# State mixer: where the 32 regrouping transfers of its inputs are issued

## The chip, the cores and the metric

The kernel runs on one core of one Trainium2 chip. The metric is the device time of one execution in microseconds (us); the median of several runs is compared. A profile is one further execution, recorded by the hardware profiler.

## The reference

A block of several layers on one sequence of 512 tokens of width 1024, all in float32: a pooling and gated-delta mixer with an MLP, a sparse-attention mixer, and last a state mixer (S5). The change is in the state mixer alone:

```python
u, z = jnp.split(h @ w_in, 2, axis=-1)
u = u.astype(f32).reshape(bsz, seq, G, C)          # 64 groups of 16 channels
...
bu_re = jnp.einsum('gpc,bkgc->bkgp', bb_re, u_c)   # input of the states
bu_im = jnp.einsum('gpc,bkgc->bkgp', bb_im, u_c)
...                                                # linear recurrence over time
y = jnp.einsum('gcp,bkgp->bkgc', cr32, xr) - jnp.einsum('gcp,bkgp->bkgc', ci32, xi)
...
y = jnp.moveaxis(y, 0, 1).reshape(bsz, seq, G, C) + d_skip.astype(f32) * u
y = jax.nn.gelu(y.reshape(bsz, seq, SSM_WIDTH)).astype(h.dtype)
ga, gb = jnp.split(y @ w_glu, 2, axis=-1)
y = ga * jax.nn.sigmoid(gb)
y = y * jax.nn.silu(z)
return y @ w_out
```

## The kernel before

**The weight stream.** Every linear layer takes its weights from one stream of 336 halves, each 128x512 float32 (256 KB). SyncE (SP) loads half n into place n modulo 4 of `raw` (lines 392 to 400), and waits before each load until GpSimd (POOL) has split half n-4 (`half_split`). POOL splits a half into a leading and a rest part, `wh` and `wl` (`split_weights`, lines 1557 and 1559), after half n-4 has been used by TensorE (`half_used`). TensorE (PE) makes a product of 128 rows as three matmuls (lines 418 to 420). So PE, POOL and SP follow one another around two rings of four places.

**The state mixer.** Its input layer ("sin") has 16 tiles of 512 tokens, two halves of the stream each: halves 256 to 287. `in_tile(n)` on PE makes tile n. Tiles 0 to 7 are u, tiles 8 to 15 are z. The states are worked on in four quarters q of 16 groups. For a quarter:

- VectorE (DVE) evicts u tiles 2q and 2q+1 (`evict_u`, line 2234).
- `store_u(q)` on ScalarE (ACT) writes them to DRAM (line 1462, 512 KB, semaphore `u_stored[q]`).
- `regroup_u(q)` reads them back in another order, as eight transfers of 64 KB, each onto 16 partitions (line 1469, `uc_in[q]`). In DRAM a run is 64 floats, 256 bytes, so one transfer is 256 such pieces.
- `chunk_inputs(q)` on PE (line 969) waits for all eight and for `load_b(q)`, and `chunk_states(q)` on DVE (lines 2252 to 2269) computes the recurrence.
- `chunk_outputs(q)` on PE (lines 988, 990) needs the states and `load_y(q)`. ACT evicts it (`evict_y`, line 1475), `turn_outputs(q)` transposes it on PE (line 1001), DVE adds the skip term (line 2278), and ACT applies the gelu.

ACT's DMA queue also issues the tables: `load_b` (line 1432, 1024 KB), `load_e` (lines 1435 and 1436, 512 and 256 KB) and `load_y` (lines 1439 and 1440, 2 x 1024 KB). Quarters 0 and 1 of b and e, and quarter 0 of y, are loaded before the stage; the others during it.

Each engine runs its program strictly in the order written. On PE the stretch that matters here is

```python
in_tile(7)
chunk_outputs(0)
in_tile(8)
turn_outputs(0)
chunk_inputs(2)
in_tile(9)
chunk_outputs(1)
in_tile(10)
turn_outputs(1)
chunk_inputs(3)
```

`turn_outputs(0)` waits for `evict_y(0)`, which on ACT stands behind `regroup_u(2)` and `load_y(1)`.

Of the kernel before, what the change touches and what calls it, by code (L numbers as in the profile page):

```python
# [41 lines left out]
SC = 16  # L42
SP = 64
FR = 8
# [8 lines left out]
def bases(counts):  # L53
    at, out = 0, {}
    for name, n in counts.items():
        out[name] = at
        at += n
    return out, at


SLOT0, NSLOT = bases(SLOTS)
# [20 lines left out]
def build(nc, A, scratch, out_dram):  # L82
# [6 lines left out]
    with ctx:  # L89
# [3 lines left out]
        def sem(name):  # L93
            return ctx.enter_context(nc.semaphore(name))
# [4 lines left out]
        def place(name, shape, dtype=f32, over=None, at=0):  # L99

            size = 4 * int(np.prod(shape[1:]))
            if over is None:
                start = plan[0]
                plan[0] += size + -size % 64
            else:
                start = PLACE[over] + at
            PLACE[name] = start
            return nc.alloc_sbuf_tensor_at(name, shape, dtype, offset=start)
# [10 lines left out]
        RING = 4  # L119
        raw = place("raw", [128, RING, 512])  # L120
# [26 lines left out]
        def view(t, at, *dims):  # L147
            n = int(np.prod(dims))
            v = t[:, at:at + n]
            if len(dims) == 2:  # L150
                return v.rearrange("p (a b) -> p a b", b=dims[1])
            if len(dims) == 3:
                return v.rearrange("p (a b c) -> p a b c", b=dims[1], c=dims[2])
            return v
# [82 lines left out]
        uc = view(bigA, 8192, SG, NC8)  # L237
# [55 lines left out]
        u_stored, uc_in = ([sem(f"u_{n}_{q}") for q in range(4)] for n in ("stored", "regrouped"))  # L293
# [11 lines left out]
        half_loaded = [sem(f"half{j}_loaded") for j in range(RING)]  # L305
        half_lead, half_split = sem("half_lead"), sem("half_split")
# [85 lines left out]
        @block.sync  # L392
        def _(sp):
            for j in range(RING):
                sp.dma_start(raw[:, j, :], A["wstream"][j]).then_inc(half_loaded[j], 16)
            with sp.Fori(1, 2 * NSLOT // RING) as m:
                for j in range(RING):

                    sp.wait_ge(half_split, m * RING + j - RING + 1)
                    sp.dma_start(raw[:, j, :], A["wstream"][m * RING + j]).then_inc(half_loaded[j], 16)  # L400


        @block.tensor
# [639 lines left out]
        def _(act):  # L1043
# [376 lines left out]
            for n in range(LAG, PAIRS + LAG + 1):  # L1420
                m = n - LAG - 1
# [29 lines left out]
            def evict_z(n):  # L1451
                act.wait_ge(half_used, 2 * SLOT0["sin"] + 2 * n + 2)
                act.wait_ge(tile_evicted, TILE0["sin"] + n)
                act.activation(szT[:, n - 8, :], ps[:, n % 2, :], ACT.Copy).then_inc(tile_evicted, 1)
# [5 lines left out]
            def store_u(q):  # L1460
                act.wait_ge(tile_evicted, TILE0["sin"] + 2 * q + 2)
                act.dma_start(scratch["u"][q].rearrange("h p f -> p h f"), suP[:, 2 * q:2 * q + 2, :]).then_inc(u_stored[q], 16)

            def regroup_u(q):

                act.wait_ge(u_stored[q], 16)
                by_frame = scratch["u"][q].rearrange("h (g c) (j n) -> j c (h g) n", c=SC, j=FR)
                for j in range(FR):
                    act.dma_start(uc[112 - 16 * j:128 - 16 * j, q * 16:q * 16 + 16, :], by_frame[j]).then_inc(uc_in[q], 16)

            def evict_y(q):
                act.wait_ge(y_mm, q + 1)
                if q:
                    act.wait_ge(y_turned, q)
                act.activation(y1.rearrange("p j (g c) -> p g j c", c=SC),
                               ps[:, 6:8, :].rearrange("p b (g j c) -> p (b g) j c", g=4, c=SC), ACT.Copy).then_inc(y_ev, 1)
# [7 lines left out]
                    act.activation(YH[:, 2 * q + half, :], xs[:, half, :], ACT.Copy).then_inc(y_lead, 1)  # L1484

            store_u(0)
            regroup_u(0)
            store_u(1)
            regroup_u(1)
            store_u(2)  # L1490
            act.wait_ge(w_mm, 1)
            load_b(2)
            act.wait_ge(x_done, 1)
            load_e(2)
            store_u(3)
            regroup_u(2)
            act.wait_ge(y_mm, 1)
            load_y(1)
            evict_y(0)
            act.wait_ge(w_mm, 2)  # L1500
            load_b(3)
            evict_z(8)
            regroup_u(3)
            act.wait_ge(x_done, 2)
            load_e(3)
            gelu(0)
# [966 lines left out]
```

## Time and profile before

| | us |
|---|---|
| median of 3 runs (1293.67 to 1295.06) | 1293.73 |
| the profiled execution | 1296.91 |
| its span in the trace | 1295.1 |
| TensorE busy in the span | 1221.5 |

Times of the rows further down are microseconds from the span's start. The state mixer's input layer runs from about 1023 to 1150. The engine names of the rows are PE (TensorE matmul), PEld (its weight load), DVE (VectorE), ACT (ScalarE), POOL (GpSimd) and SP (SyncE); "ACTq" and "SPq" are the instructions with which ScalarE and SyncE issue transfers. The name bigA in such a row covers the regrouped inputs `uc`, uT the stored u tiles, bigB the tables and states, raw the weight ring.

### The profile page before, as it was taken

How to read it: one execution, taken by the hardware profiler on the slowest of the kernel's cores; microseconds unless marked ns; L12 is line 12 of the kernel's file. 1: busy time of each engine (PE TensorE's matmuls, PEld its weight loads, DVE VectorE, ACT ScalarE, POOL GpSimd, SP SyncE). 2: the span in 40 equal slices, each digit the busy share in tenths (PEclk: the TensorE clock that was granted, in tenths of full speed). 3: DMA queues.
4: the chain of work that ended last, by engine and by line, in shares of the span. 5: the costliest groups of instructions: out<-in, count | busy, mean ns of one | idle time of the engine just before them, and what ended most of it. 6: DMA issues, size and time to landing. Idle time of an engine off the chain costs nothing.

```text
span 1295.1 us, 20778 instructions
## 1 busy us (share of the span) xinstructions
PE 1221.5 (94%) x7578; PEld 975.2 (75%) x7578; DVE 722.4 (56%) x1075; ACT 407.9 (31%) x836; POOL 877.2 (68%) x868
## 2 busy tenths in 40 slices
PE   7999999999999999999999999887879998999996
PEld 5678897778887788877788887554547786778884
DVE  5968664589499111479438245455542558932223
ACT  4175745253201133211300014566651201341111
POOL 7766631878799776789777366587675774557772
PEclk9999999999999999999999999999999999999998
DMA  6323100353325433255495113010006369523331
GB/s 207 96 66 81 50 4 9 106 137 97 97 82 203 162 99 97 82 148 151 141 335 160 53 55 90 23 33 1 1 1 223 102 155 268 212 79 95 95 97 73
DMA packets 86721, 138.18 MB, mean 107 GB/s; under 512 B 16403, under 2 KB 34416, under 8 KB 85616
## 3 DMA queue, kind: packets, MB, share of 16 engines
q1 hardware_dynamic: 48384, 88.10, 23.3%
q10 hardware_dynamic: 38256, 48.97, 12.0%
q8 instruction: 54, 0.88, 0.3%
q14 instruction: 27, 0.22, 0.1%
HBM read 119.19 MB, written 20.91 MB: 108 GB/s over the span
## 4 chain that ended last, share of the span: by engine, by line
PE 72%; DVE 10%; POOL 8%; ACT 5%; issue 3%; ACTq 1%; DMA 1%; DVEq 0%; POOLq 0%
PE ps L418 19%; PE ps L419 19%; PE ps L420 19%; POOL wl L1559 5%; POOL wh L1557 3%; PE ps L905 3%; PE ps L594 2%; DVE bigB L2173 2%; PE ps L893 2%; ACT bigB L1394 1%; PE ps L799 1%; ACT bigB L1401 1%; DVE bigB L1713 1%; PE ps L584 1%; DVE bigA L1739 1%
## 5 line engine op out<-in xcount | busy, mean ns | idle before, releaser
L1559 POOL TENSOR_TENSOR wl<-raw,wh 128x512 fp32r<-128x512 f32 x336 | 495.3, 1474 | 27.0
L1557 POOL CAST wh<-raw 128x512 fp32r<-128x512 f32 x336 | 257.8, 767 | 285.2 <-PE ps L420 243.8
L418 PE MATMUL ps<-uH,wh 128*128 128x512 f32 x664 | 262.2, 395 | 1.3 <-DVE uL L1662 1.3
L420 PE MATMUL ps<-uH,wl 128*128 128x512 f32 x664 | 258.5, 389 | 0.0
L419 PE MATMUL ps<-uL,wh 128*128 128x512 f32 x664 | 258.4, 389 | 0.0
L418 PEld LDWEIGHTS ps<-uH,wh 128*128 128x128 f32 x664 | 124.7, 188 | 29.8 <-issue 2.4
L419 PEld LDWEIGHTS ps<-uL,wh 128*128 128x128 f32 x664 | 124.7, 188 | 26.5 <-issue 1.4
L420 PEld LDWEIGHTS ps<-uH,wl 128*128 128x128 f32 x664 | 124.6, 188 | 26.3
L1623 POOL TENSOR_SCALAR bigB<-bigB,small 128x128 f32<-128x128 f32 (+3 forms) x128 | 78.9, 631 | 48.3 <-DVE small L2181 48.3
L418 PE MATMUL ps<-ffH,wh 128*128 128x512 f32 x256 | 101.1, 395 | 5.3 <-POOL wl L1559 5.3
L419 PE MATMUL ps<-ffL,wh 128*128 128x512 f32 x256 | 99.7, 390 | 0.0
L420 PE MATMUL ps<-ffH,wl 128*128 128x512 f32 x256 | 99.7, 390 | 0.0
L1401 ACT ACTIVATE bigB<-bigB,small 128x128 f32<-128x128 f32 (+3 forms) x128 | 70.4, 553 | 44.4 <-DVE small L2173 44.4
L1682 DVE TENSOR_TENSOR hT<-hT,ps 128x512 f32<-128x512 f32 x40 | 27.5, 687 | 70.7 <-PE ps L420 70.2
L905 PE MATMUL ps<-bigB,bigA 128*64 128x512 f32 (+3 forms) x256 | 39.6, 451 | 27.1 <-ACT bigB L1394 26.1
L418 PEld LDWEIGHTS ps<-ffH,wh 128*128 128x128 f32 x256 | 48.1, 188 | 18.6 <-POOL wl L1559 7.4
L905 PEld LDWEIGHTS ps<-bigB,bigA 128*64 128x64 f32 x256 | 20.6, 140 | 48.2 <-issue 42.9
L420 PEld LDWEIGHTS ps<-ffH,wl 128*128 128x128 f32 x256 | 48.0, 188 | 10.3
L2009 DVE TENSOR_TENSOR ffL<-bigB,ffH 128x512 f32 x16 | 11.4, 712 | 79.6 <-ACT ffH L1320 79.6
L419 PEld LDWEIGHTS ps<-ffL,wh 128*128 128x128 f32 x256 | 48.1, 188 | 9.5
L1672 DVE TENSOR_TENSOR acc<-acc,xs 128x512 f32<-128x512 f32 x41 | 51.8, 1276 | 0.7
L418 PE MATMUL ps<-mH,wh 128*128 128x512 f32 x128 | 51.0, 399 | 1.1 <-DVE mL L1877 1.0
(396 smaller groups left out, 2252.0 us busy)
## 6 DMA issues: line engine op xcount, KB each, us to landing
raw<-wstream SPq DMA_DIRECT2D x336, 256.0 KB, 2.7
b_powers_scratch<-bigB ACTq DMA_DIRECT2D x4, 1024.0 KB, 4.8
c_powers_scratch<-bigB ACTq DMA_DIRECT2D x8, 512.0 KB, 4.3
lags_scratch<-lag_rows_scratch ACTq DMA_DIRECT2D x8, 512.0 KB, 8.7
bigB<-b_powers_scratch ACTq DMA_DIRECT2D x4, 1024.0 KB, 9.5
bigB<-lags_scratch ACTq DMA_DIRECT2D x4, 1024.0 KB, 6.8
bigB<-c_powers_scratch ACTq DMA_DIRECT2D x4, 1024.0 KB, 9.8
hT<-x ACTq DMA_DIRECT2D x4, 512.0 KB, 7.6
```

The costliest lines, as they stand in the source:

```text
L418: pe.matmul(out, lh, rh, start=first, stop=False)
L419: pe.matmul(out, lh, rl, start=False, stop=False)
L420: return pe.matmul(out, ll, rh, start=False, stop=last)
L594: i = pe.matmul(o[P], left[P, tt, c], ident[P, 64 * half:64 * half + 64] if right is None else right[P, tt, c], start=True, stop=True)
L893: m = pe.transpose(ps[:, 4 + at // 512, at % 512:at % 512 + 128], src[:, kt * 128:(kt + 1) * 128], ident)
L905: i = pe.matmul(ps[64 * half:64 * half + 64, 7, kt * 128:512], vtok[:, kt, b * 256 + h * DH:b * 256 + (h + 1) * DH], probT[g % 2][:, half, ...
L1401: m = act.activation(p, p, ACT.Exp, scale=-1.0, bias=anmax[:, n % NBUF, i, half:half + 1], accum_out=asum[:, n % NBUF, i, half:half + 1])
L1557: pool.tensor_copy(wh[:, j, :], raw[:, j, :]).then_inc(half_lead, 1)
L1559: pool.tensor_tensor(wl[:, j, :], raw[:, j, :], wh[:, j, :].bitcast(f32), ALU.subtract).then_inc(half_split, 1)
L1623: m = pool.tensor_scalar(p, p, rsum[:, n % NBUF, i, half:half + 1], gate[:, qt, 1 + b, h:h + 1], ALU.mult, ALU.mult)
L1672: dve.tensor_tensor(acc[:, i, :], acc[:, i, :], xs[:, i if n == 2 else k % 2, :], ALU.add).then_inc(sq_added, 1)
L1682: dve.tensor_tensor(hT[:, n, :], hT[:, n, :], ps[:, n % 4, :], ALU.add).then_inc(tile_evicted, 1)
```

## The change

The 32 transfers of `regroup_u` leave ACT's program and go into SP's, between the loads of halves 264 to 279 of the weight stream. SP now waits for `u_stored[q]` before each. Per quarter q it issues half 264+4q; half 265+4q, then two regrouping transfers; half 266+4q, then two; half 267+4q, then four. All else is as before.

```diff
@@ block.sync
-            with sp.Fori(1, 2 * NSLOT // RING) as m:
-                for j in range(RING):
-
-                    sp.wait_ge(half_split, m * RING + j - RING + 1)
-                    sp.dma_start(raw[:, j, :], A["wstream"][m * RING + j]).then_inc(half_loaded[j], 16)
+            def load_weights(lo, hi):
+                with sp.Fori(lo // RING, hi // RING) as m:
+                    for j in range(RING):
+
+                        sp.wait_ge(half_split, m * RING + j - RING + 1)
+                        sp.dma_start(raw[:, j, :], A["wstream"][m * RING + j]).then_inc(half_loaded[j], 16)
+
+            def load_half(n):
+                sp.wait_ge(half_split, n - RING + 1)
+                sp.dma_start(raw[:, n % RING, :], A["wstream"][n]).then_inc(half_loaded[n % RING], 16)
+
+            def regroup_u(q, j):
+
+                sp.wait_ge(u_stored[q], 16)
+                by_frame = scratch["u"][q].rearrange("h (g c) (j n) -> j c (h g) n", c=SC, j=FR)
+                sp.dma_start(uc[112 - 16 * j:128 - 16 * j, q * 16:q * 16 + 16, :], by_frame[j]).then_inc(uc_in[q], 16)
+
+            first = 2 * SLOT0["sin"] + 8
+            load_weights(RING, first)
+            for q in range(4):
+                for n in range(4):
+                    load_half(first + 4 * q + n)
+                    if n:
+                        regroup_u(q, 2 * n - 2)
+                        regroup_u(q, 2 * n - 1)
+                    if n == 3:
+                        regroup_u(q, 6)
+                        regroup_u(q, 7)
+            load_weights(first + 16, 2 * NSLOT)
@@ block.scalar
             store_u(0)
-            regroup_u(0)
             store_u(1)
-            regroup_u(1)
             store_u(2)
             act.wait_ge(w_mm, 1)
             load_b(2)
             act.wait_ge(x_done, 1)
             load_e(2)
             store_u(3)
-            regroup_u(2)
             act.wait_ge(y_mm, 1)
             load_y(1)
             evict_y(0)
             act.wait_ge(w_mm, 2)
             load_b(3)
             evict_z(8)
-            regroup_u(3)
             act.wait_ge(x_done, 2)
             load_e(3)
```

ScalarE's order in the state mixer's input layer before (u_scratch is the DRAM copy of u; bigA<-u_scratch is a regrouping transfer; line 1475 is `evict_y`, line 1454 `evict_z`):

```order
L1462 DMA u_scratch<-uT 128x2x512
L1432 DMA bigB<-b_powers_scratch 128x2x1024
L1435 DMA bigB<-rotations_scratch 128x2x512
L1436 DMA bigB<-decays_scratch 128x512
L1462 DMA u_scratch<-uT 128x2x512
L1469 DMA bigA<-u_scratch 16x16x64 x8
L1439 DMA bigB<-lags_scratch 128x2048
L1440 DMA bigB<-c_powers_scratch 128x2x1024
L1475 ACTIVATE bigB<-ps 128x8x8x16
L1432 DMA bigB<-b_powers_scratch 128x2x1024
L1454 ACTIVATE mixT<-ps 128x512
L1469 DMA bigA<-u_scratch 16x16x64 x8
```

The same place now (the lines have moved by 24, or 17 behind the removed function):

```order
L1456 DMA bigB<-b_powers_scratch 128x2x1024
L1459 DMA bigB<-rotations_scratch 128x2x512
L1460 DMA bigB<-decays_scratch 128x512
L1486 DMA u_scratch<-uT 128x2x512
L1463 DMA bigB<-lags_scratch 128x2048
L1464 DMA bigB<-c_powers_scratch 128x2x1024
L1492 ACTIVATE bigB<-ps 128x8x8x16
L1456 DMA bigB<-b_powers_scratch 128x2x1024
L1478 ACTIVATE mixT<-ps 128x512
```

Both runs of eight are gone: the loads of the tables, and the eviction of line 1492, now follow the stores of u directly. On SyncE, in the third quarter (q = 2), where before there was only a loop of loads of halves (raw<-wstream), there now stands:

```order
L405 DMA raw<-wstream 128x512 x2
L411 DMA bigA<-u_scratch 16x16x64 x2
L405 DMA raw<-wstream 128x512
L411 DMA bigA<-u_scratch 16x16x64 x2
L405 DMA raw<-wstream 128x512
L411 DMA bigA<-u_scratch 16x16x64 x4
```

The quarter's last regrouping transfer stands behind four loads of halves and seven other regrouping transfers.

## Rows read from the trace of the kernel before

**Rows 1.** Part 1 of the page: busy time and share of the span.
```profile
PE 1221.5 (94%) x7578; PEld 975.2 (75%) x7578; DVE 722.4 (56%) x1075; ACT 407.9 (31%) x836; POOL 877.2 (68%) x868
```
**Rows 2.** Waits of PE, 1030 to 1150: total, times, longest.
```profile
PE ps L1001 <- ACT bigB L1475: 2.1, 1, 2.1
PE ps L969 <- DMA bigA<-u_scratch: 1.5, 1, 1.5
```
**Rows 3.** Timeline of PE: start, length, line [idle before <-releaser].
```profile
1051.80 2.08 PE L969 MATMUL ps<-bigA,bigB 128*64 128x64 f32 x64
...
1064.91 2.08 PE L969 MATMUL ps<-bigA,bigB 128*64 128x64 f32 x64
...
1077.34 0.50 PE L418 MATMUL ps<-sH,wh 128*128 128x512 f32 x1
...
1085.23 1.09 PE L1001 MATMUL ps<-const_table,bigB 128*128 128x128 f32 x8 [2.14 <-ACT bigB L1475]
1087.85 3.61 PE L969 MATMUL ps<-bigA,bigB 128*64 128x64 f32 x64 [1.52 <-DMA bigA<-u_scratch]
...
1116.06 0.66 PE L988 MATMUL ps<-bigB,bigA 128*64 128x128 f32 x8
```
**Rows 4.** Timeline of ACT and of its issues (ACTq).
```profile
1039.56 3.95 ACTq L1469 DMA_DIRECT2D bigA<-u_scratch  x8
...
1050.39 3.91 ACTq L1469 DMA_DIRECT2D bigA<-u_scratch  x8
...
1071.44 0.54 ACTq L1432 DMA_DIRECT2D bigB<-b_powers_scratch  x1
...
1073.82 0.37 ACTq L1462 DMA_DIRECT2D u_scratch<-uT  x1
1074.37 8.67 ACTq L1469 DMA_DIRECT2D bigA<-u_scratch  x8
1083.08 0.46 ACTq L1439 DMA_DIRECT2D bigB<-lags_scratch  x1
...
1084.15 1.02 ACT L1475 ACTIVATE bigB<-ps 128x1024 f32<-128x1024 f32 x1 [51.42 <-issue]
```
**Rows 5.** The chain of waits, 1015 to 1145: issue to landing of two transfers.
```profile
1071.02 3.33 DMA u_scratch<-uT
...
1081.78 6.02 DMA bigA<-u_scratch
```
**Rows 6.** Busy time by stretch: PE, PEld, DVE, ACT, POOL, PEclk, DMA share, GB/s.
```profile
1086.00:1095.00 9.00, 7.48 (x83) 6.56 (x82) 6.37 (x9) 0.00 (x0) 0.47 (x1) 0.81 0.98 366
```
**Rows 7.** The same view, the stretch of the slow chunk_inputs(2).
```profile
1087.80:1091.40 3.60, 3.55 (x65) 3.49 (x65) 1.38 (x2) 0.00 (x0) 0.00 (x0) 0.53 1.01 402
```
**Rows 8.** DMA queues, 1082 to 1086 (q10 is ACT's).
```profile
DMA packets 2280, 0.87 MB, mean 217 GB/s; under 512 B 2166, under 2 KB 2166, under 8 KB 2261
```
**Rows 9.** DMA queues, 1087.5 to 1091.5 (q1 is SP's): packets, MB, share.
```profile
q10 hardware_dynamic: 227, 1.20, 73.6%
q1 hardware_dynamic: 219, 0.42, 27.3%
```
**Rows 10.** DMA queues, 1045 to 1046.
```profile
q1 hardware_dynamic: 82, 0.17, 88.0%
q10 hardware_dynamic: 117, 0.03, 22.1%
```
**Rows 11.** Landing of weight loads (L400) issued from 1040 to 1050.
```profile
DMA to landing us min/median/max: 2.6/3.0/4.5
```
**Rows 12.** Timeline of POOL: casts of halves 266 and 270.
```profile
1043.84 0.61 POOL L1557 CAST wh<-raw 128x512 fp32r<-128x512 f32 x1 [0.75 <-PE ps L420]
...
1056.96 0.87 POOL L1557 CAST wh<-raw 128x512 fp32r<-128x512 f32 x1 [3.00 <-PE ps L420]
```
**Rows 13.** Timeline of DVE: chunk_states(2) begins and ends.
```profile
1091.67 0.69 DVE L2252 TENSOR_TENSOR bigB<-ps,bigB 128x512 f32<-128x512 f32 x1 [2.49 <-PE ps L969]
...
1104.29 0.69 DVE L2269 TENSOR_TENSOR bigB<-bigB 128x504 f32<-128x504 f32 x1
```

More of the change, by code:

```diff
@@ L1462, in store_u @@
                 act.dma_start(scratch["u"][q].rearrange("h p f -> p h f"), suP[:, 2 * q:2 * q + 2, :]).then_inc(u_stored[q], 16)
[L1464 to L1469, printed above, removed]
             def evict_y(q):
```

## The prediction

> **What bounds the kernel now.** I start with the page's busy times: PE is busy for 1221.5 us, 94% of the span [rows 1], so only a change in PE's idle time or clock can show. Next, the waits of PE inside the state mixer's input layer: there are two, 2.1 us in `turn_outputs(0)` and 1.5 us in `chunk_inputs(2)` [rows 2]. The timeline of PE places them. Tile 8 begins at 1077.34 and is done 2.14 us before the transposes of line 1001, at about 1083.1; these transposes of line 1001 begin at 1085.23, and the 64 matmuls of line 969 at 1087.85, where the last regrouping transfer of quarter 2 lands [rows 3]. A third loss is hidden in a length: these 64 matmuls take 3.61 us, and the same 64 of quarters 0 and 1 take 2.08 [rows 3]. The granted clock is 0.53 in that stretch [rows 7], about the lower of the two levels (1.2 GHz), after PE had idled 3.7 of the 4.8 us before it [rows 3]. So quarter 2's hand-over costs 2.14 + 1.52 + (3.61 - 2.08) = 5.2 us on PE. After 1091.4 PE has no gap in this stage that a wait explains until its end.
>
> Why is it late? ACT issues the regrouping transfers of quarter 2 in 8.67 us, where quarters 0 and 1 take 3.95 and 3.91 [rows 4], and the last, issued at 1081.78, lands 6.02 us later [rows 5]. It stands in ACT's queue behind the loads of b, of the rotations and decays, and a store, 2.3 MB issued from 1071.44 to 1073.82. `evict_y(0)` runs at 1084.15 because ACT is held by those issues [rows 4].
>
> **What the change does, part by part.**
>
> *The issues leave ACT.* In quarter 2 ACT is free after `store_u(3)` at 1074.2. PE's `chunk_outputs(0)`, for which `load_y(1)` waits, ends where tile 8 begins, at 1077.34 [rows 3]. So `load_y(1)` is issued at 1077.4 to 1078.4 in place of 1083.08, `evict_y(0)` runs at about 1078.5 to 1079.5, and `load_b(3)` is issued at about 1079.5 in place of 1084.18. `turn_outputs(0)` finds its input at 1083.1: the wait of 2.14 us goes.
>
> *Quarters 0 and 1 on SP.* SP stands at half 266 until `u_stored[0]` arrives, at 1039.5 (ACT's first regrouping issue is at 1039.56 for the same reason [rows 4]). Eight issues in 3.95 us and four loads between or behind them at 0.33 us each put its last regrouping issue at about 1044.2, and even with the 6.02 us of a crowded landing [rows 5] it is there at 1050.2; PE asks at 1051.80 [rows 3]. Half 266 is issued at 1040.6 and lands 3.0 us later [rows 11], at 1043.6; POOL wants it at 1043.84 [rows 12]. PE wants its split only in tile 5, behind `chunk_inputs(0)`, at 1053.9 [rows 3]. The same in quarter 1: `u_stored[1]` at 1050.4 [rows 4], half 270 issued at 1051.7 and landed at 1054.7, before POOL's cast at 1056.96 [rows 12]; the last regrouping transfer, issued at about 1055.1, is there by 1061, and PE asks at 1064.91 [rows 3]. I cost both quarters at nothing. The cover is 1.6 to 4 us; were it gone, PE would wait for the rest.
>
> *Quarter 2 on SP.* `u_stored[2]` lands at 1071.02 + 3.33 = 1074.35 as before [rows 5]. SP then has ten transfers up to the last regrouping one: eight of these and halves 274 and 275 between them. On each of the 16 DMA engines that is, counted as the profile counts packets (128 pieces of 2 KB for a half, 256 of 256 bytes for a regrouping transfer, and one closing packet an engine), 2 x 9 + 8 x 17 = 154 packets. How do two filled queues share an engine? From 1087.5 to 1091.5 ACT's queue moved 227 packets and SP's 219, though ACT's carried 1.20 MB and SP's 0.42 [rows 9]; with small ones on one side it is 82 to 117 [rows 10]. So the queues take turns packet by packet, not byte by byte. A piece of 256 bytes on SP's queue then waits for a 2, 4 or 8 KB piece of ACT's at every turn. That is what the change brings about: before, all eight small transfers stood in one queue and went through in one go, 2166 small packets in 4 us, 0.5 us a transfer [rows 8].
>
> ACT's queue has per engine some 43 packets left when SP's begin (rotations 17, decays 9, store 17), and behind them now `load_y(1)` with 9 + 17 and `load_b(3)` with 17, together 86. SP's 154 outlast them all. So the last regrouping transfer lands after all of ACT's transfers that are issued by then:
> 1. The four old transfers of ACT's queue are through at about 1082, as before: in rows 8 the small packets begin there. What SP moves beside them (two regrouping transfers and half 274, 1.6 us of engine time) replaces two loads of halves.
> 2. `load_y(1)` and `load_b(3)`, 3.15 MB, and half 275, 0.26 MB, at the 366 GB/s that such a mix makes [rows 6]: 9.3 us.
> 3. The 43 turns of step 2 also pass two regrouping transfers, 1.0 us; four are left, 2.0 us [rows 8].
> 4. The last packets of rows 8 pass at 1086, and the landing is at 1087.80 [rows 5]: 1.8 us more.
>
> 1082 + 9.3 + 1.0 + 2.0 + 1.8 = 1096.1, against 1087.85 now: `chunk_inputs(2)` is 8.3 us later, though `turn_outputs(0)` is done 2 us sooner. Idle from 1084 on, PE again starts at the lower clock, as in rows 7, so the 3.61 us stay.
>
> *What follows.* From there all moves together, by 8.3. The states of quarter 2 begin on DVE when line 969 has finished, as at 1091.67 now, and end at 1105 where `chunk_outputs(2)` begins at 1116.06 [rows 3, 13]: both shift alike. Quarter 3's transfers have PE's whole extra wait to land in. Halves 274 to 277 arrive before 1097, and tile 9 begins at 1099.7. The removed ACT issues after 1084 save nothing, since no wait of PE ends there [rows 2].
>
> **A rule against it.** In the stretch of rows 7 the 16 DMA engines are full (share 1.01, 402 GB/s), and rows 9 show both queues' packets in them at once; what SP issues adds no room. The Trainium skill, DMA: Bandwidth & Descriptors, section Issuing engines are not separate DMA queues, says that transfers from SyncE, ScalarE and GpSimd end up on the same 16 DMA engines, and that a second issuing engine only saves the time of issuing. By that rule alone the sum would be about nothing in place of +8.3; rows 9 agree with its first half. What it would mean here, worked out from rows, is rival 3.
>
> **Sum.** +8.3 us. The profiled execution took 1296.91, 3.2 us over the median; its parts are as long in the other runs, so I put the difference on the median: 1293.7 + 8.3 = 1302.0.
>
> **Bounds of the unknown.** No row shows small packets on SP's queue against large ones on ACT's. From above: were the 3.15 MB moved while each small piece also costs its own turn in full, another 2 to 3 us, 1306. From below: the ratio of rows 10, 1.4 small to one large, changes nothing, since 154 / 86 is 1.8. At 2 to 1 only 77 of ACT's 86 packets pass ahead, which spares 9 packets of 4 KB an engine (0.6 MB, 1.6 us at 366 GB/s) and the 2.0 us of step 3: a landing at 1092.5, 1298.4.
>
> **The rivals.**
> 1. *It works: faster.* SP's queue, nearly empty, gets its share at once, and the small packets pass several to one of ACT's. Of the 154, all must pass in the 43 turns before `load_y(1)`: 154 / 43, or 3.6 to 1. Then they land by 1084, PE waits for nothing and keeps its clock, and all 5.2 us are gained: 1288.5. For it: the removed queueing is real [rows 4, 5], and small packets are short. Against it: rows 9 and 10. It decides from 2.4 to 1 on: with four more us of ACT's load (1.46 MB, some 22 packets) 65 turns have passed by 1086, which is what a landing at 1087.85 needs. Chance 0.2, with its partial forms (1288.5 to 1291).
> 2. *Slower, as forecast:* 0.65 (1298 to 1306).
> 3. *No change.* The engines' work ahead of the last piece is what it was, the landing stays near 1087.85, and PE waits 3.7 us in one piece in place of two: 1293.7 within 2.6. For it: a late issue of ACT's loads, if their issue is held back as the regrouping ones were [rows 4]. Chance 0.11.
> 4. *Slower by SP's standing still.* From 1055 to 1074.35 SP can load nothing, and half 274 comes 16 us later than now. It is issued at about 1075.4; PE wants it behind `chunk_inputs(2)`, at 1086 at the earliest. Were the landing as in rival 1 and a half to take over 8 us, PE would wait for POOL's split, 2 to 4 us: 1292 to 1297. Chance 0.04.
>
> **How the numbers follow.** About 0.2% (2.6 us) is what a measurement of this kernel can tell from no change. Faster by more than that: rival 1, 0.20. Within it: 0.12, rival 3 and a little of 4. Slower: 0.68. The time is that of the likeliest case, 1302.0. The range from 1290 to 1306 takes in the forecast's bounds, the case of no change, and the edge of rival 1; it leaves out most of rival 1 and a small tail above. The forecast's own range is 1298 to 1306.
>
> **What would show it.** In the profile after: line 1475 for quarter 0 near 1079, no wait of PE in line 1001, one wait of PE in line 969 for bigA<-u_scratch of 11 to 13 us that ends near 1096, the 64 matmuls again 3.6 us at about 0.5 of the clock, and in the queues from 1082 to 1092 about as many packets of q1 as of q10. In quarters 0 and 1 line 969 begins at 1051.8 and 1064.9 as now. I am wrong if quarter 2's last regrouping transfer lands before 1088, or if PE waits in tiles 5 to 9 for `wl`.

## The result, and the profile after

The changed kernel is slower: 1306.03 us median (1304.57 to 1314.76, 8 runs) against 1294.43 (1292.17 to 1298.17, 8 runs), a ratio of 1.0083 with a 95% interval of 1.0060 to 1.0107. In the profiled execution the span is 1304.4 us in place of 1295.1.

The waits of PE from 1030 to 1150 (engine and line, what it waited for, total, times, longest), changed kernel:

```profile
PE ps L993 <- DMA bigA<-u_scratch: 13.9, 1, 13.9
```

Of the two waits of [rows 2] one is gone and the other has grown from 1.5 to 13.9 us. The timeline of PE (start, length, line, idle before) and, under it, that of ScalarE and of its DMA issues:

```profile
1051.07 2.08 PE L993 MATMUL ps<-bigA,bigB 128*64 128x64 f32 x64
...
1097.18 3.55 PE L993 MATMUL ps<-bigA,bigB 128*64 128x64 f32 x64 [13.94 <-DMA bigA<-u_scratch]
...
1117.67 2.09 PE L993 MATMUL ps<-bigA,bigB 128*64 128x64 f32 x64
...
1159.65 0.50 PE L442 MATMUL ps<-yH,wh 128*128 128x512 f32 x1 [0.69 <-ACT mixT L1478]
```

```profile
1073.08 0.39 ACTq L1486 DMA_DIRECT2D u_scratch<-uT  x1
1076.74 0.34 ACTq L1463 DMA_DIRECT2D bigB<-lags_scratch  x1
1077.11 0.71 ACTq L1464 DMA_DIRECT2D bigB<-c_powers_scratch  x1
1077.87 1.03 ACT L1492 ACTIVATE bigB<-ps 128x1024 f32<-128x1024 f32 x1 [45.85 <-issue]
1077.90 0.80 ACTq L1456 DMA_DIRECT2D bigB<-b_powers_scratch  x1
1082.40 0.60 ACT L1478 ACTIVATE mixT<-ps 128x512 f32<-128x512 f32 x1 [3.51 <-PE ps L444]
1083.82 0.53 ACTq L1459 DMA_DIRECT2D bigB<-rotations_scratch  x1
```

ScalarE is free: the eviction of line 1492 runs at 1077.87, not at 1084.15 [rows 4], and `load_y(1)`, `load_b(3)` and `load_e(3)` are all issued by 1085. SyncE's issues:

```profile
1073.60 1.18 SPq L411 DMA_DIRECT2D bigA<-u_scratch  x2
1074.82 0.51 SPq L405 DMA_DIRECT2D raw<-wstream  x1
1075.37 1.23 SPq L411 DMA_DIRECT2D bigA<-u_scratch  x2
1076.65 1.20 SPq L405 DMA_DIRECT2D raw<-wstream  x1
1077.89 9.48 SPq L411 DMA_DIRECT2D bigA<-u_scratch  x4
```

The last four regrouping transfers take 9.48 us to issue, and the chain of waits shows the last of them from issue to landing:

```profile
1084.42 12.71 DMA bigA<-u_scratch
```

The reason is in the DMA queues from 1082 to 1092 (packets, MB, share of 16 engines; q10 is ScalarE's, q1 SyncE's):

```profile
q10 hardware_dynamic: 788, 3.03, 86.2%
q1 hardware_dynamic: 793, 0.51, 17.9%
```

As many packets of the one as of the other, but six times the bytes. SyncE's small ones wait for ScalarE's large ones, turn by turn. Last, the busy time of the idle stretch and of the matmuls behind it (PE, PEld, DVE, ACT, POOL, then the granted clock):

```profile
1083.00:1097.00 14.00, 0.24 (x3) 0.00 (x0) 2.83 (x4) 3.47 (x6) 3.75 (x4) 0.64 1.07 314
1097.00:1101.00 4.00, 3.82 (x65) 3.71 (x66) 0.05 (x1) 0.00 (x0) 3.25 (x4) 0.57 1.16 212
```

PE starts again at the lower clock, as in [rows 7], so that loss stays.

**A measure for the experiments.** Single runs of one of these kernels scatter by 10 to 15 us (e2_hold_all: 1296.24 to 1310.99). Where profiles show it, it is the attention stage, where PE's granted clock differs from run to run: from 800 to 1000 us it is 0.99 in e12_act_clear, which starts `chunk_inputs(0)` at 1051.54, and 0.94 in e1_q01_sp, which starts it at 1062.06. e5_q2_act, with 0.95, is as late, at 1061.02; the traces with 0.98 to 1.00 start it between 1048.6 and 1054.1.

```profile
800.00:1000.00 200.00, 165.80 (x1048) 108.56 (x1047) 91.37 (x328) 108.53 (x322) 129.56 (x186) 0.99 0.13 42
```

```profile
800.00:1000.00 200.00, 165.81 (x1002) 104.21 (x1001) 87.69 (x322) 105.40 (x316) 122.00 (x179) 0.94 0.07 21
```

So I also read two distances in each profile, from the start of `chunk_inputs(0)`: to the start of `chunk_inputs(2)`, and to the first matmul of the next layer (the "stretch"). In the table they are in us; each is from one profile.

| kernel | to chunk_inputs(2) | stretch | ratio to before (95%) |
|---|---|---|---|
| before | 36.05 | 98.5 | 1 |
| changed | 46.11 | 108.6 | 1.0083 (1.0060 to 1.0107) |
| e1_q01_sp | 35.90 | 98.4 | 0.9997 (0.9976 to 1.0018) |
| e2_hold_all | 36.24 | 100.6 | 1.0042 (1.0016 to 1.0068) |
| e3_hold_b_e | 41.97 | 104.8 | 1.0074 (1.0047 to 1.0101) |
| e4_b2_first | 33.78 | 94.8 | 1.0001 (0.9979 to 1.0023) |
| e5_q2_act | 34.08 | 95.1 | 0.9972 (0.9950 to 0.9994) |
| e6_sp_clear | 32.11 | 100.5 | 1.0028 (1.0001 to 1.0055) |
| e7_act_clear | 32.13 | 93.5 | 0.9982 (0.9958 to 1.0005) |
| e8_hold_e3 | 44.51 | 108.1 | one run |
| e9_rg_first | 44.38 | 108.0 | one run |
| e10_act_clear_q3_sp | 32.10 | 98.8 | 0.9997 (0.9975 to 1.0019) |
| e11_b2_first_q3_sp | 32.11 | 93.1 | 0.9945 (0.9917 to 0.9973) |
| e12_act_clear | 32.35 | 94.3 | 0.9967 (0.9940 to 0.9994) |

For the changed kernel these are 1097.18 - 1051.07 and 1159.65 - 1051.07.

### The profile page after: what moved, and what is told of

It reads as the page before. It is cut to its first block, busy times and chain, and to the rows that moved or that the text cites. A ratio compares the mean times of both kernels' runs of the same rounds, so it can differ in the third digit from the quotient of the medians.

```text
span 1304.4 us, 20727 instructions
## 1 busy us (share of the span) xinstructions
PE 1221.1 (94%) x7578; PEld 975.8 (75%) x7578; DVE 719.0 (55%) x1075; ACT 408.0 (31%) x836; POOL 876.2 (67%) x868
## 3 DMA queue, kind: packets, MB, share of 16 engines
q10 hardware_dynamic: 29552, 46.88, 10.7%
## 4 chain that ended last, share of the span: by engine, by line
PE 72%; DVE 10%; POOL 8%; ACT 4%; issue 3%; DMA 2%; SPq 1%; ACTq 0%; DVEq 0%; POOLq 0%
PE ps L442 19%; PE ps L444 19%; PE ps L443 19%; POOL wl L1572 4%; POOL wh L1570 3%; PE ps L929 3%; PE ps L618 2%; DVE bigB L2186 2%; PE ps L917 2%; ACT bigB L1418 1%; PE ps L823 1%; ACT bigB L1425 1%; DMA bigA<-u_scratch 1%; PE ps L608 1%; DVE bigB L1726 1%
```

## The experiments

**Which quarter costs it.** Quarters 0 and 1 on SyncE only:

```diff
-            for q in range(4):
+            for q in range(2):
...
             store_u(3)
+            regroup_u(2)
             act.wait_ge(y_mm, 1)
...
             evict_z(8)
+            regroup_u(3)
```

> Quarters 0 and 1 are regrouped from SyncE, quarters 2 and 3 from ScalarE as in the kernel before. Theory A (turns: in quarter 2 every 256-byte packet on SyncE's queue waits for a large one of ScalarE's, and ScalarE's queue holds the loads of y, b and e then; quarters 0 and 1 have idle time to land in): as the kernel before, ratio 0.998 to 1.002, chunk_inputs(2) starts near 1087. Theory B (small transfers issued by SyncE among the halves of the weights cost time as such, by standing still or by slow landings): slower by a part of the 10 us, 2 to 5 us.

35.90 and 98.4 us, as before: these two quarters cost nothing, and theory B falls as far as they go. Then quarter 2 alone back to ScalarE, 0, 1 and 3 on SyncE:

```diff
                 for n in range(4):
                     load_half(first + 4 * q + n)
+                    if q == 2:
+                        continue
...
             store_u(3)
+            regroup_u(2)
```

> Quarters 0, 1 and 3 are regrouped from SyncE, quarter 2 alone from ScalarE as before. Measured from the start of chunk_inputs(0) to the first matmul of the next layer, the kernel before takes 98.5 us and the changed one 108.6. Theory A (only quarter 2 meets a filled queue while TensorE waits for it): 98 to 99.5 us, ratio 0.998 to 1.002. Rival D (quarter 3's transfers, whose issue SyncE also holds up, cost a part): 100 us or more, with a wait for bigA in chunk_inputs(3).

95.1 us: better than the kernel before, by 3.5, which I had not expected. PE's timeline:

```profile
1093.41 1.09 PE L1027 MATMUL ps<-const_table,bigB 128*128 128x128 f32 x8 [1.09 <-ACT bigB L1501]
1095.10 2.08 PE L995 MATMUL ps<-bigA,bigB 128*64 128x64 f32 x64 [0.60 <-DMA bigA<-u_scratch]
```

Quarter 2 arrives 2.0 us sooner, and the 64 matmuls, after 1.7 us of idle time in place of 3.7, take 2.08 us and not 3.61: the other 1.5. SyncE, waiting for `u_stored[3]`, now holds halves 278 and 279 back while quarter 2 passes; the queues from 1081 to 1094 of this trace (`chunk_inputs(0)` at 1061.02) hold nothing of SyncE's:

```profile
q10 hardware_dynamic: 3428, 3.60, 108.4%
q8 instruction: 1, 0.02, 0.5%
```

In e1_q01_sp, which differs in quarter 3 alone (`chunk_inputs(0)` at 1062.06), SyncE's queue in the same place, from 1082.2 to 1095.4, shows two halves running beside ScalarE's transfers:

```profile
q1 hardware_dynamic: 293, 0.53, 11.5%
```

At 366 GB/s [rows 6] these 0.53 MB are 1.4 of the 2.0 us; the other 0.6 is open. Since e5_q2_act, with quarters 0, 1 and 3 on SyncE, loses nothing, all of the change's loss is quarter 2's.

**What holds quarter 2.** The changed kernel, with ScalarE's loads held until quarter 2 is regrouped: first all of them, with `evict_y(0)` ahead, then only b(3) and e(3):

```diff
             act.wait_ge(y_mm, 1)
-            load_y(1)
             evict_y(0)
+            act.wait_ge(uc_in[2], 8 * 16)
+            load_y(1)
             act.wait_ge(w_mm, 2)
             load_b(3)
```

> The changed kernel, but ScalarE evicts y(0) first and then waits until quarter 2 is regrouped before it issues load_y(1), load_b(3) and load_e(3), 5.0 MB by the profile's packets. Theory A: the ten transfers of SyncE meet only what is left of the old four of ScalarE; the last lands at about 1086 to 1087, the whole is 9 to 10 us faster than the changed kernel, ratio to the kernel before 0.998 to 1.001. Theory B: the last one still lands after 1093, ratio 1.005 or more. Theory C (halves 274 and 275 come too late and hold TensorE): no better than the changed kernel either, since they are issued at the same times.

```diff
             load_y(1)
             evict_y(0)
+            act.wait_ge(uc_in[2], 8 * 16)
             act.wait_ge(w_mm, 2)
             load_b(3)
```

> The changed kernel, with only load_b(3) and load_e(3) held back until quarter 2 is regrouped (1.8 MB); load_y(1), 2.1 MB, stays ahead. Theory A: the dose counts, 1.8 MB at 366 GB/s is 5.0 us: the last transfer lands near 1092, ratio to the kernel before about 1.004 (1.003 to 1.006). Theories B and C: as the changed kernel, 1.007 to 1.009.

The dose counts: 46.1 us with all of it ahead, 42.0 without 1.8 MB, 36.2 without 3.9 MB. (The 5.0 MB that I had expected for e2_hold_all are wrong: y(1), b(3) and e(3) are 2.1 + 1.05 + 0.79 MB, and after their release, from 1087.3 to 1103.3, ScalarE's queue moved 3.91 MB in that trace and both queues together 5.04.) SyncE's program is the same in all three, and halves 274 and 275 are issued within 0.5 us of the same distance from `chunk_inputs(0)`, so theory C falls too. Both ratios were foretold wrong: 1.0042 for e2_hold_all, where at most 1.001 was expected, and 1.0074 for e3_hold_b_e, where at most 1.006 was. The stretches are 2.1 and 6.3 us longer than before, which would be 1.0016 and 1.0049, at the lower ends of the two intervals. Of the 2.1 us, 1.8 are a new wait, for the held `load_y(1)`; PE's timeline of e2_hold_all:

```profile
1087.34 3.43 PE L993 MATMUL ps<-bigA,bigB 128*64 128x64 f32 x64 [4.06 <-DMA bigA<-u_scratch]
...
1098.47 0.66 PE L1012 MATMUL ps<-bigB,bigA 128*64 128x128 f32 x8 [1.84 <-issue]
```

"issue" names no releaser, but the c powers, issued at 1087.68, landed 10.7 us later, at 1098.4.

**The term that was left out.** `load_e(3)` alone held back:

```diff
             act.wait_ge(x_done, 2)
+            act.wait_ge(uc_in[2], 8 * 16)
             load_e(3)
```

> The changed kernel, with load_e(3) alone (0.79 MB) held back until quarter 2 is regrouped. The prediction did not count load_e(3) among ScalarE's transfers that go ahead. If it is the missing term, chunk_inputs(2) starts 44.0 us after chunk_inputs(0) in place of 46.1 (0.79 MB at 366 GB/s is 2.1 us), and the stretch from chunk_inputs(0) to the next layer takes 106.5 us in place of 108.6. If something else was missed (a lower rate, late issues): 46 and 108.5 as in the changed kernel.

44.51: 1.6 us of the 2.1 expected. The stretch gained only 0.5, for PE stayed at the lower clock longer after this idle stretch than in the changed kernel. The granted clock is the third number from the end, e8_hold_e3 above, the changed kernel below:

```profile
1101.00:1104.00 3.00, 3.00 (x11) 2.41 (x10) 2.65 (x5) 1.13 (x3) 1.33 (x2) 0.63 1.13 299
```

```profile
1101.00:1104.00 3.00, 3.00 (x14) 2.44 (x13) 2.93 (x5) 0.00 (x0) 0.62 (x2) 1.00 1.16 197
```

**Turns or bytes.** Quarter 2's transfers in one piece ahead of halves 274 and 275:

```diff
                     load_half(first + 4 * q + n)
+                    if q == 2 and n == 1:
+                        for j in range(FR):
+                            regroup_u(q, j)
+                    if q == 2:
+                        continue
```

> The changed kernel, with quarter 2's eight regrouping transfers issued by SyncE in one piece, ahead of halves 274 and 275. If the queues take turns by packets, the small packets still outlast ScalarE's (136 against 112 an engine) and only half 275 and 274, 0.52 MB, no longer pass ahead: chunk_inputs(2) starts 1.4 us earlier, 44.7 us after chunk_inputs(0) in place of 46.1. If the queues shared by bytes, the 0.5 MB of the eight would be through in 4 to 6 us beside ScalarE's, and it would start below 36 us.

44.38, near the 44.7 that the turns give and far from the 36 of a sharing by bytes. Its queues from 1080.0 to 1081.5, where SyncE's hold almost only 256-byte pieces and ScalarE's 8 KB ones:

```profile
q10 hardware_dynamic: 68, 0.54, 93.2%
q1 hardware_dynamic: 68, 0.02, 6.0%
```

The turns are also fine ones. From 1083 to 1087 this trace has 697 packets of the two queues, 4 KB on ScalarE's and 256 bytes on SyncE's but for closing packets of 4 bytes. Taken in the order of their starts, over all 16 engines together, neither queue is ever more than 4 packets ahead of the other.

**Clearing the queue.** What stands ahead of quarter 2 should matter as much when ScalarE issues. First, `load_b(2)` moved ahead in the kernel before:

```diff
-            store_u(2)
             act.wait_ge(w_mm, 1)
             load_b(2)
+            store_u(2)
             act.wait_ge(x_done, 1)
             load_e(2)
             store_u(3)
             regroup_u(2)
```

> The kernel before, with load_b(2) issued ahead of store_u(2), at about 1054 in place of 1071, when the DMA engines have room. Theory A says that what stands ahead of quarter 2's regrouping on the same queue sets its landing: 1.05 MB less at 366 GB/s, so it lands near 1085 in place of 1087.8, ScalarE's eviction is done before TensorE asks, and 3 to 5 us are gained: ratio 0.996 to 0.998. If the landing were set by the eight transfers themselves (their issue on ScalarE or their 2048 small packets), nothing would change: 0.999 to 1.001.

It did: PE's timeline has both waits nearly gone, and the 64 matmuls take 2.08 us again.

```profile
1082.88 1.09 PE L1001 MATMUL ps<-const_table,bigB 128*128 128x128 f32 x8 [0.40 <-ACT bigB L1475]
1084.96 2.08 PE L969 MATMUL ps<-bigA,bigB 128*64 128x64 f32 x64 [0.99 <-DMA bigA<-u_scratch]
```

The stretch of this profile is 3.8 us shorter, which would be a ratio of 0.9971. The measured one, 1.0001 (0.9979 to 1.0023), does not confirm it and lies above it: 5 of the 12 runs took 1300 us or more. Why the runs do not show the gain is open. Then `load_e(2)` behind `regroup_u(2)` as well. ScalarE's order is then:

```python
             act.wait_ge(w_mm, 1)
             load_b(2)
             store_u(2)
             store_u(3)
             regroup_u(2)
             act.wait_ge(x_done, 1)
             load_e(2)
```

> The kernel before (regrouping from ScalarE), with load_b(2) ahead of store_u(2) and load_e(2) behind regroup_u(2), so that only store_u(3) stands ahead of quarter 2. Theory A says that the issuing engine does not matter once nothing large stands ahead or beside: the last regrouping transfer lands near 1081, all of the 5.2 us are gained: the stretch takes 93 to 94 us, ratio 0.995 to 0.997. If ScalarE's issuing were what held quarter 2 in the kernel before, the wait for the eviction would stay: 96 us or more.

And the counterpart with all regrouping on SyncE, where ScalarE also has `load_b(2)` and then `store_u(2)` ahead of these lines:

```python
             store_u(3)
             act.wait_ge(y_mm, 1)
             evict_y(0)
             act.wait_ge(uc_in[2], 8 * 16)
             act.wait_ge(x_done, 1)
             load_e(2)
             load_y(1)
             act.wait_ge(w_mm, 2)
             load_b(3)
```

> The changed kernel (all regrouping from SyncE), with ScalarE's queue cleared for quarter 2: load_b(2) at about 1054 ahead of store_u(2), evict_y(0) early, and load_e(2), load_y(1), load_b(3), load_e(3) only after quarter 2 is regrouped. Theory A: SyncE's ten transfers meet only store_u(3); the last lands by about 1081 to 1082, before TensorE asks at 1083; the stretch takes 93 to 96 us in place of 108.6, ratio to the kernel before 0.996 to 0.999; a small new wait for load_y(1) of up to 2 us may show in chunk_outputs(1). Theory B (small transfers from SyncE are slow as such): still a wait of several us for bigA.

Both reach `chunk_inputs(2)` after 32.1 us, with no wait there: PE sees no difference between the issuing engines once nothing large stands ahead or beside. (PE itself asks no earlier, so a difference in when the transfers land before that would not show.) But e6_sp_clear lost 6.0 us again in `chunk_outputs(1)`: `load_y(1)` waited for quarter 2, and then ran beside quarter 3's small packets and behind `load_e(2)`; the c powers, issued at 1084.85, landed 12.5 us later. I had allowed 2 us for that.

```profile
1097.42 1.12 PE L1012 MATMUL ps<-bigB,bigA 128*64 128x128 f32 x8 [6.03 <-issue]
```

Its stretch is 100.5 us, where 93 to 96 was expected, and its ratio 1.0028, where 0.996 to 0.999 was. e7_act_clear has 93.5 us, as expected, and 0.9982 (0.9958 to 1.0005), whose interval still holds 1.

**A version that beats both.** First e7_act_clear's order on ScalarE, with quarters 0, 1 and 3 on SyncE:

> Quarter 2 regrouped from ScalarE with its queue cleared as in e7_act_clear, quarters 0, 1 and 3 from SyncE. Neither half 278 nor 279 then runs beside quarter 2. No wait is left to remove but 0.4 us: the stretch takes 93.2 to 93.8 us (98.5 in the kernel before), ratio 0.995 to 0.998. If quarter 3 on SyncE meets the loads of y(1), b(3) and e(3) and comes late for chunk_inputs(3), a wait for bigA appears there and the stretch takes 95 us or more.

No: `chunk_outputs(1)` waits 3.0 us, for c powers issued at 1082.23 that land 13.6 us later. Next, quarters 0, 1 and 3 on SyncE still, but `load_e(2)` back in its old place and only `load_b(2)` moved:

> Quarter 2 regrouped from ScalarE behind load_e(2) and store_u(3), load_b(2) ahead of store_u(2); quarters 0, 1 and 3 from SyncE. Theory A: against e4_b2_first two halves less run beside quarter 2 (1.4 us), so its remaining waits of 0.4 and 1.0 us go, and against e10 load_y(1) is not behind load_e(2), so no wait of 3 us in chunk_outputs(1): the stretch takes 93.3 to 94.5 us (98.5 before), ratio 0.995 to 0.998. If the small packets of quarter 3 on SyncE's queue are what held load_y(1) up in e10, the wait in chunk_outputs(1) is still there, 1 us or more, and the stretch takes over 95 us.

Yes: no wait of PE from 1050 to 1170 but 0.7 us at the next layer, the stretch 93.1, and a ratio of 0.9945 (0.9917 to 0.9973), 1290.65 us against 1297.72 for the kernel before in the runs taken with it.

```profile
1083.27 2.08 PE L995 MATMUL ps<-bigA,bigB 128*64 128x64 f32 x64
```

The small packets of quarter 3 on SyncE alone are thus not what made e10_act_clear_q3_sp wait. The stretch is 5.4 us shorter, 0.9958 of the whole. Last, e7_act_clear again:

> The kernel of e7_act_clear again, for its ratio, since the runs scatter by up to 10 us with the clock of the attention stage: the stretch again 93.3 to 94.0 us, ratio 0.995 to 0.998.

94.3 us, 0.3 over what was expected, with a wait of 0.9 us in `chunk_outputs(1)`; 0.9967 (0.9940 to 0.9994).

## Why the prediction was right, and where its size was off

- *Quarters 0 and 1 cost nothing:* so it was, by e1_q01_sp. The forecast that halves would land before POOL's casts missed a little: in quarter 0 POOL waited 1.1 and 1.3 us for halves 266 and 267. PE saw none of it.
- *ScalarE is freed, line 1001's wait goes:* so it was, at 1077.87.
- *The queues take turns by packets, so the last small transfer outlasts all of ScalarE's:* this was the forecast's core, taken from [rows 9], and 788 to 793 packets show it. e2_hold_all and e3_hold_b_e show that ScalarE's loads were the cause.
- *The sum, +8.3:* measured, `chunk_inputs(2)` came 10.1 us later against `chunk_inputs(0)`, and the median ratio is 10.7 us of 1294.4. The median of 1306.03 thus stands at the upper edge of the forecast's 1298 to 1306, and the wait is 13.9 us, not 11 to 13. The mis-sized term is step 2: it counts `load_y(1)` and `load_b(3)`, 3.15 MB, and not `load_e(3)`, 0.79 MB, which also went ahead. The prediction does not say why. In the kernel before this load stood behind `regroup_u(3)` and was issued at 1097.38; now it waits only for `chunk_states(1)` and is issued at 1083.82. e8_hold_e3 measures it: 1.6 us. 8.3 + 1.6 = 9.9 of the 10.1. That run has exactly the loads of step 2 ahead, and its 44.5 us are 8.5 more than before, for a sum of 8.3. Its steps fit too: ScalarE's queue has all but 12 of its packets through by 1092.5, which is 1091.4 in the times of the sum (1.08 us earlier), where the sum has 1091.3.
- *The small clock term:* the 64 matmuls took 3.55 us, as foretold.
- *What follows:* half 276 arrived at 1097.6 and 277 by 1099.5, not before 1097 as I had said, yet PE had no wait for them. That the loss is not given back was right: the stretch is 10.05 us longer, the distance to `chunk_inputs(2)` 10.06.
- *Rival 1* needed several small packets to one large; the trace has one to one. *Rival 3* had the landing stay near 1087.85; it came at 1097.18. The rule of the Trainium skill that stood beside it, DMA: Bandwidth & Descriptors, section Issuing engines are not separate DMA queues, has two halves. The trace agrees with the first, that transfers from either engine run on the same 16 DMA engines: their share is 1.07 from 1083 to 1097 with both queues at work. It differs from the second: here the second queue did not merely save issue time, it cost 10 us, since it changed who waits for whom. *Rival 4:* SyncE did stand still for 17 us and POOL waited 18.4 for half 274, with no cost to PE, whose own wait covered it.

## What to carry to other kernels

In these runs two queues share the DMA engines by turns, not by bytes: a run of many small pieces that something waits for must not be set against large transfers on the other queue, and is served better in the same queue behind few of them. Before moving an issue, list all that the freed engine will then issue earlier, to the last transfer, because that is what the moved one will meet. The gain was in clearing the way: one 1 MB load moved to a stretch where the DMA engines had room (in the kernel before their share is 0.53 from 1054 to 1071), and no weights beside quarter 2.

## What the runs showed of the hardware

- The turns are finer than a transfer. The Trainium skill, DMA: Bandwidth & Descriptors, section Queues, rings and completion order, says that an engine drains a whole packet, typically 9 to 17 descriptors, from one queue before it goes to the next. If such a packet is one engine's share of a transfer, 17 pieces for a regrouping transfer and 9 for an 8 KB table load, 1.9 small pieces should pass for each large one. e9_rg_first shows 68 to 68, and no queue more than 4 pieces ahead in 697, where a drained packet would be a lead of 9 to 17 on one engine alone. (What the profile counts as a packet is one such piece.) The runs differ from the page here, for transfers of these shapes.
- DVE was faster while POOL stood still: `chunk_states(1)` took 10.9 us (1072.88 to 1083.79) in the changed kernel and 13.4 (1073.63 to 1087.04) before, where POOL casts from 1080.51 on and DVE's steps grow from 0.69 to up to 1.66 us. That the idle POOL is the cause is not shown.
- After an idle stretch of 12 to 14 us PE's clock stayed at the lower level for different times: some 3.6 us of work in the changed kernel, some 6 in e8_hold_e3 and e9_rg_first. Why is open.
- The attention stage's clock differs between executions (0.94 to 1.00 from 800 to 1000 us, where these programs are the same), and the two traces with the lowest clock reach `chunk_inputs(0)` 6.9 us or more after all others; its cause is open, too.
